# Key rows and value rows of a product-key layer, gathered by two indirect transfers per pick

### Which function is being tuned?

```python
def _peer(h, w_q, sub_keys, u_tab, v_tab):
    ...
    s1, i1 = lax.top_k(s[:, :, 0], K)
    s2, i2 = lax.top_k(s[:, :, 1], K)
    ...
    top_s, pos = lax.top_k(comb, K)
    experts = jnp.take_along_axis(cand, pos, axis=-1)
    gate = jax.nn.softmax(top_s, axis=-1).astype(h.dtype)
    ...
    def chunk_fn(args):
        xc, ec, gc = args
        a = jax.nn.gelu(jnp.einsum('nd,nhkd->nhk', xc, u_tab[ec]))
        return jnp.einsum('nhk,nhkd->nd', gc * a, v_tab[ec])
```

### What does the change do?

The table `uv` becomes two tables, `u` and `v`. Each pick issues two indirect transfers of 128 rows of 4 KB, the key rows into the first half of the place and then the value rows into the second half, each with a semaphore of its own per place. `scored` waits for the key rows, `values_of` for the value rows, and SyncE for both of the last pick. Places, waits for freed places and all arithmetic stay as they are.

```diff
-        row_in = [sem(f"peer_row_in_{i}") for i in range(EARLY + LATE)]
+        key_row_in = [sem(f"peer_key_row_in_{i}") for i in range(EARLY + LATE)]
+        value_row_in = [sem(f"peer_value_row_in_{i}") for i in range(EARLY + LATE)]
...
-        def row_landed(g):
-
-            return row_in[row_place[g]], 16 * row_place[:g + 1].count(row_place[g])
+        def key_row_landed(g):
+
+            return key_row_in[row_place[g]], 16 * row_place[:g + 1].count(row_place[g])
+
+        def value_row_landed(g):
+
+            return value_row_in[row_place[g]], 16 * row_place[:g + 1].count(row_place[g])
...
                 def values_of(g):
 
                     t = g // (PICKS // TT)
+                    pe.wait_ge(*value_row_landed(g))
                     pe.wait_ge(pick_d, g + 1)
...
-                sp.wait_ge(*row_landed(PICKS - 1))
+                sp.wait_ge(*key_row_landed(PICKS - 1))
+                sp.wait_ge(*value_row_landed(PICKS - 1))
...
                 def scored(g):
 
                     t, row = g // (PICKS // TT), m["rows_of_uv"][row_place[g]][:, 0:D]
-                    ve.wait_ge(*row_landed(g))
+                    ve.wait_ge(*key_row_landed(g))
...
-                    gp.indirect_dma_start(m["rows_of_uv"][row_place[g]], None, dram["uv"],
+                    place = m["rows_of_uv"][row_place[g]]
+                    gp.indirect_dma_start(place[:, 0:D], None, dram["u"],
                                           bass.IndirectOffsetOnAxis(ap=m["expert"][:, g:g + 1], axis=0)) \
-                      .then_inc(row_in[row_place[g]], 16)
+                      .then_inc(key_row_in[row_place[g]], 16)
+                    gp.indirect_dma_start(place[:, D:2 * D], None, dram["v"],
+                                          bass.IndirectOffsetOnAxis(ap=m["expert"][:, g:g + 1], axis=0)) \
+                      .then_inc(value_row_in[row_place[g]], 16)
...
-    W["uv"] = np.concatenate([a["peer_u_2"][0], a["peer_v_2"][0]], 1)
+    W["u"], W["v"] = a["peer_u_2"][0], a["peer_v_2"][0]
```

More of the change, by code:

```diff
@@ L3534, in shapes @@
     if 2 in stages:
-        got["keys"], got["uv"] = (P, SLOT), (PE_E, 2 * D)
+        got["keys"], got["u"], got["v"] = (P, SLOT), (PE_E, D), (PE_E, D)
     if 3 in stages:
@@ L3735, in arrays @@
     if 2 in stages:
-        got["in_keys"], got["in_uv"] = W[2]["keys"], W[2]["uv"]
+        got["in_keys"], got["in_u"], got["in_v"] = W[2]["keys"], W[2]["u"], W[2]["v"]
     if 3 in stages:
```

### What does the profiler show before the change?

One profiled execution on the slowest core, in us unless ns is written; L12 is line 12 of the kernel. 1 busy time (PEld: TensorE's weight loads), 2 busy tenths in 40 slices (PEclk: granted clock), 3 DMA queues, 4 the chain that ended last, 5 costly groups with the idle time before them and its releaser, 6 DMA issues.

```text
span 2610.6 us, 43192 instructions
## 1 busy us (share of the span) xinstructions
PE 2390.6 (92%) x16108; PEld 1562.1 (60%) x16108; DVE 1253.5 (48%) x3104; ACT 976.4 (37%) x2122; POOL 279.1 (11%) x270
## 2 busy tenths in 40 slices
PE   7999989999999999999999999898877787799998
PEld 5679965555555545555568798443222232288997
DVE  2554542222222222222225657866666666567875
ACT  3344332112122111122124545554444434455874
POOL 0000000000000000000000001344444444200000
PEclk9999989999999999999999999999999999999999
DMA  7666689999999998999966655999999999843453
GB/s 280 263 252 254 228 336 414 422 422 422 421 422 422 422 422 359 422 422 422 422 245 247 262 220 211 422 421 421 421 422 421 421 421 421 364 143 138 162 184 139
DMA packets 121701, 884.58 MB, mean 339 GB/s; under 512 B 13536, under 2 KB 13536, under 8 KB 14304
## 3 DMA queue, kind: packets, MB, share of 16 engines
q1 hardware_dynamic: 83520, 607.16, 58.1%
q0 software_dynamic: 38048, 275.60, 25.5%
HBM read 881.66 MB, written 1.05 MB: 338 GB/s over the span
## 4 chain that ended last, share of the span: by engine, by line
PE 65%; DMA 23%; ACT 5%; DVE 4%; issue 2%; SPq 1%; POOL 0%; ACTq 0%; DVEq 0%; POOLq 0%
PE psum L844 14%; PE psum L1154 14%; DMA work<-in_uv,work 14%; PE psum L1186 7%; PE psum L1532 6%; DMA work<-in_stream 5%; DMA weight_ring<-in_stream 4%; PE psum L1625 2%; PE psum L1100 2%; PE psum L1121 2%; PE psum L693 2%; PE psum L917 2%; PE psum L867 2%; PE psum L751 1%; ACT work L2889 1%
## 5 line engine op out<-in xcount | busy, mean ns | idle before, releaser
L1532 PE MATMUL psum<-work 128*128 128x512 f32 x1024 | 500.0, 621 | 117.1 <-ACT work L3324 116.7
L1532 PEld LDWEIGHTS psum<-work 128*128 128x128 f32 x1024 | 181.2, 193 | 426.5 <-ACT work L3324 275.0
L2524 DVE CUSTOM_DVE_ANT_0 work<-work 128x1024 f32<-128x1024 f32 x256 | 313.6, 1225 | 214.0 <-DMA work<-in_uv,work 213.2
L2164 DVE TENSOR_TENSOR work<-psum,work 128x256 f32<-128x256 f32 x132 | 56.0, 424 | 699.0 <-PE psum L1132 699.0
L1154 PE MATMUL psum<-work 128*64 128x256 f32 x3168 | 370.9, 386 | 18.1 <-DMA work<-in_stream 11.3
L1780 DVE TENSOR_TENSOR ring_parts<-weight_ring,peer_parts 128x1024 fp32r<-128x1024 f32 x218 | 261.4, 1222 | 200.7 <-ACT peer_parts L2957 154.6
L2957 ACT ACTIVATE peer_parts<-weight_ring 128x1024 fp32r<-128x1024 f32 x218 | 224.2, 1052 | 255.4 <-DMA weight_ring<-in_stream 154.8
L1154 PEld LDWEIGHTS psum<-work 128*64 128x64 f32 x3168 | 224.0, 138 | 155.4 <-issue 34.6
L3514 POOL DMA_INDIRECT work<-in_uv,work x256 | 273.4, 1068 | 380.9 <-PE psum L1532 342.0
L1186 PE MATMUL psum<-weight_ring,work 128*64 128x512 f32 x1056 | 243.9, 599 | 28.3 <-ACT work L3133 25.2
L3115 ACT ACTIVATE work<-psum 128x256 f32<-128x256 f32 x132 | 50.6, 383 | 371.1 <-PE psum L1154 371.1
(11 more groups left out here) (378 smaller groups left out, 3262.9 us busy)
## 6 DMA issues: line engine op xcount, KB each, us to landing
weight_ring<-in_stream SPq DMA_DIRECT2D x322, 1024.0 KB, 7.4
work<-in_stream SPq DMA_DIRECT2D x192, 1024.0 KB, 21.5
chunkbuf<-in_stream SPq DMA_DIRECT2D x64, 1024.0 KB, 21.6
work<-in_uv,work POOLq DMA_INDIRECT x256, 22.6
work<-in_rows POOLq DMA_DIRECT2D x1, 1312.0 KB, 14.6
xT<-in_x POOLq DMA_DIRECT2D x1, 1024.0 KB, 11.6
work<-in_ctx POOLq DMA_DIRECT2D x1, 1024.0 KB, 9.6
work<-in_keys POOLq DMA_DIRECT2D x1, 1024.0 KB, 7.0
```

The lines of the kernel that those rows point to most:

```text
L1532: mm = pe.matmul(psum[:, 2 * t + h, :], m["diag"][:, g % DIAGS, :], m["rows_of_uv"][row_place[g]][:, D + h * 512:D + (h + 1) * 512], start ...
L2164: ve.tensor_tensor(tb, psum[:, 6, 0:256].rearrange("p (q k) -> p q k", q=4), m["b_gu"][:, slice(b0, b0 + 4) if q is None else bass.ds(b0, ...
L2524: ve.tensor_tensor_reduce(row, row, m["h_nat"][:, t, :], 1.0, 0.0, ALU.mult, ALU.add, m["score"][:, g:g + 1]).then_inc(pick_s, 1)
```

### How long did it take before?

| | us |
|---|---|
| Time, median of 3 runs | 2606.76 |
| The profiled execution's own time | 2612.47 |
| Its span | 2610.6 |
| TensorE matmuls busy | 2390.6 (92%) |
| VectorE busy | 1253.5 (48%) |
| ScalarE busy | 976.4 (37%) |
| GpSimd busy | 279.1 (11%) |

### What did the forecast say?

The prediction took DMA transfer rate as the pick stage's bound, replaced after the change by GpSimd's gather issue: 61 us more until the last issue, less some 15 us for a shorter queue, +46 us, so 2652 us, range 2617 to 2690.

### What happened to the run time?

Slower: a run takes 0.69% more time than it did.

The changed kernel takes 2626.86 us (median of 4 runs, 2625.04 to 2629.64). The kernel before, on the same chip, took 2608.69 us. The ratio is 1.0069 with a 95% interval of 1.0055 to 1.0083: slower by 18.2 us.

A forecast was written before the change was run, and what follows sets the result against it.

The forecast's parts named there:

- what bounds the stage before: Pick stage before the change: transfer rate sets the pace, DMA share 1.01 at 421 GB/s, 2.49 us per pick.
- the cost follows the number of rows: GpSimd's work on a gather: assumed to go by its rows, not its bytes, 0.94 us for 128 rows.
- The strongest way to no loss: GpSimd's gathers: work halves with bytes, two take about 1.66 us, DMA stays the pace, time stays 2607 us.
- the 15 us that a shorter queue gives back: End of pick stage: queue nearly empty, last rows land some 15 us sooner after issue than today's 22.6 us.
- Two per pick make 2.48 us at the best and 2.74 us at the mean: GpSimd's issue in the pick stage: two gathers with 0.30 us gaps per pick, replacing the DMA as pace at the mean.
- the choice of the mean: GpSimd's gather time: mean 1.068 us over all 256 used, giving 2.74 us per pick, not the best 2.48.
- 61 us until the last issue: Pick stage: GpSimd at 2.74 instead of 2.50 us per pick over 255 picks delays the last issue by 61 us.
- matter only where GpSimd keeps up: DMA in the pick stage: twice as many, smaller packets cost something, left unpriced, relevant only if GpSimd keeps up.

The follow-up runs named there:

- the four experiments that keep gathers of 128 rows: Value rows by plain transfer in the changed kernel, 2627.06 us; on the kernel before, GpSimd fills ahead of each gather: two, 2611.12 us; three, 2612.80 and 2650.48 us.
- three fills at 2.56 us per pick: Kernel before with three GpSimd fills of unused memory ahead of each gather, the third of 480 floats: 2612.80 us, ratio 1.0009.
- three at 2.73: Kernel before with three GpSimd fills of unused memory ahead of each gather, the third of 600 floats: 2650.48 us, ratio 1.0158.
- two fills: Kernel before with two GpSimd fills of 128 x 400 floats of unused memory ahead of each gather: 2611.12 us, ratio 1.0006.

### Why was the prediction right in its direction and wrong in its size?

The forecast was 2652 us, 46 us more; measured were 2626.86, 18.2 us more. The time lies inside the forecast's range of 2617 to 2690, and the loss is 0.4 of the forecast one.

**The main cause of the outcome.** The cut put two limits on the pick stage, each worth about the whole 18.2 us by itself. The first is the packets: a pick's rows of 8 KB became twice as many rows of 4 KB, in a stage in which the DMA engines were already full. With one plain transfer and one semaphore per pick, and nothing changed but the packets (256 of 4 KB for 128 of 8 KB), the kernel took 2629.39 us against 2609.94 before, 19.4 us more, and the stage moved 409 GB/s in place of 421. The same plain transfer with rows of 8 KB took 2608.47. The 12 GB/s are 0.07 us per pick, 2.56 for 2.49, and 256 picks make 18 us of it.

**The second limit is GpSimd's issue, and it is the one in front in the changed kernel.** Two gathers per pick kept GpSimd at 2.64 us per pick; its gathers have 15% of the chain that ended last, gaps without a visible wait ("issue") another 6%, and the rows land early, 7.8 us after their issue. With packets of 8 KB and GpSimd slowed by fills of unused memory, a pace of 2.56 us cost 3 us and one of 2.73 cost 42, which gives about 20 us for 2.64, interpolated and not run. The two limits do not add up: GpSimd and the DMA work side by side, and the changed kernel lost 18.2 us and not 39. Relieving GpSimd alone, with the value rows by plain transfers, left the time at 2627.06 us, with late landings again (17 us) and 409 GB/s. The opposite kernel, this GpSimd pace with whole rows, stands only as the interpolation.

**Right: what bounds the stage before, and that halving a gather's bytes does not halve its work.** A gather of 128 rows took GpSimd 0.94 us at its median with rows of 8 KB and with rows of 4 KB. The forecast said that the cost follows the number of rows; that half is not borne out, since a gather of 64 rows still took 0.89 us. The strongest way to no loss, that half the bytes take half the time, is refuted. Right, too, was the 15 us that a shorter queue gives back: 22.6 us from issue to landing became 7.8.

**The step that failed: "Two per pick make 2.48 us at the best and 2.74 us at the mean", and the choice of the mean.** The forecast multiplied the mean of the gathers of before, 1.068 us, by two and added two gaps of 0.30; from 2.74 us per pick came 61 us until the last issue, less 15. Measured were 2.64. The mean is 0.94 with a tail of long gathers: before, all that lies over 0.94 us sums to 33 us over 256 gathers, and 42 of them took more than 1.2 us. After, it sums to 35 us over 512 gathers, and 31 took more than 1.2. The forecast gave the second gather a tail of its own, and that tail did not come: 2.48 and 35 us over 256 picks are 2.62 of the 2.64. With 2.64 the same sum is 255 x 0.14 = 36, less 15, so +21 us, near the measured 18.2. The kernel whose GpSimd really had 2.73 us took 2650.48 us, close to the forecast: the mechanism was right, its term was too large.

**Where the tail comes from.** The traces show it, in rows such as these two of the kernel before:

```profile
1927.70 1.22 DVE L2524 CUSTOM_DVE_ANT_0 work<-work 128x1024 f32<-128x1024 f32 x1 [0.44 <-DMA work<-in_uv,work]
1928.20 1.53 POOL L3514 DMA_INDIRECT work<-in_uv,work  x1 [0.78 <-PE psum L1532]
```

The gather begins while VectorE multiplies a pick's key rows (1927.70 to 1928.92 us) and ends at 1929.73, 0.81 us after that multiply. In the kernel before, the changed one and the four experiments that keep gathers of 128 rows, 503 gathers took more than 1.2 us; 500 of them began within a wide operation of VectorE, nearly always this multiply, and ended 0.76 to 0.90 us after it. The other way round, 511 gathers began within an operation of 128 x 1024 with over 0.4 us of it left, and 496 of them took more than 1.2 us. So a long gather is one that waited for VectorE; no run took the multiply away to test it. How many there are goes by how GpSimd's starts fall between VectorE's multiplies, and not by how many gathers there are: the tail was 15 us with three fills at 2.56 us per pick, 35 with three at 2.73, 103 with two fills and 144 with the value rows by plain transfers, 256 gathers each.

**The other step that failed: smaller packets "matter only where GpSimd keeps up", and no price for them.** True as a sentence, but it hid a limit as large as the one that was priced. Had GpSimd kept up, the loss would have been the same; the forecast put the time of that case at 2607 us, where 2627 (value rows by plain transfers) to 2629 us (one plain transfer in packets of 4 KB) were measured. That this unpriced limit was no larger than the priced one, and so did not show in the time, is luck.

The Trainium skill's page "DMA: Bandwidth & Descriptors", section "Specifications", gives 512 B as the least transfer for line rate. The traces here do not agree at the last 3%: rows of 4 KB reach 409 to 410 GB/s where rows of 8 KB reach 421 to 422. The same page's section "Why small descriptors are slow (HBM only)" tells of a fixed overhead of about 3 cycles per packet. The trace agrees that there is a fixed part, and measures 9 ns per split (2 x 159 for 309 ns, the 5% values of the packet records).

**What stays open.** No run had the pace of 2.64 us with rows of 8 KB. What the separate semaphores for key and value rows are worth was not run alone.

### What carries over to other kernels?

Before a transfer is cut in two, look whether the DMA share is already 1 and the rows land late after their issue (22.6 us here): then the transfers are the pace, and halving 8 KB rows cost 3% of this stage although no byte was added. The share alone is not enough; it stood at 0.99 as well where GpSimd was slowed to 2.73 us per pick and the rows landed after 7.9 us. Price both sides of the cut, the issuing engine (here 0.94 us plus a gap of 0.30 for a gather of 128 rows, with 4 KB as with 8 KB) and the DMA, because relieving one leaves the other. A mean that holds a tail of long instructions must not be multiplied by a new count; take the median, look what the long ones waited for, and add the tail as a sum of its own.

### What did the runs show of the hardware that was not expected?

- Two gathers of 64 rows of 8 KB in place of one of 128 were slow with the same packets: the DMA share stayed at 1.02 while the stage moved 235 to 356 GB/s in place of 421, the median packet of 8 KB took 379 ns for 313, and the kernel took 2829.11 us. Both gathers of a pick went to 64 partitions and read the same 64 rows; which of the two made them slow was not run.
- A GpSimd that issues 0.06 us per pick more slowly than the DMA moves cost only 3 us over 255 picks: the nine picks that lay in the queue were used up first (landing after 8.6 us in place of 22.6).
- A gather that began well within one of VectorE's operations of 128 x 1024 (496 of 511 with over 0.4 us of it left) lasted until some 0.8 us after that operation's end, as if held by it. Where GpSimd was ahead of the DMA this met most gathers: 180 of 256 took more than 1.2 us with two fills per pick (mean 1.34), 187 with the value rows by plain transfers (mean 1.50), where 0.94 is the usual. Those plain transfers were not held: none of the 256 took more than 0.59 us.
